# A decoder step whose prologue is reordered: loads on three semaphores, and the first x tiles worked between the memory slabs

**Trace summary.** The page is one execution under the profiler, slowest core; times in us unless marked ns, Lnnn a source line. Parts: engine busy times, 40 slices in busy tenths (PEclk is TensorE's granted clock), DMA queues, the critical chain, the costliest instruction groups (busy, mean ns, idle before and its releaser), DMA issues.

```text
span 3600.5 us, 49357 instructions
## 1 busy us (share of the span) xinstructions
PE 3433.0 (95%) x17978; PEld 2758.6 (77%) x17978; DVE 2157.6 (60%) x3400; ACT 1470.1 (41%) x2774; POOL 1855.3 (52%) x2298
## 2 busy tenths in 40 slices
PE   6899999999999999889999999999999999999998
PEld 5588778887778877777777887777777788778886
DVE  4375535677766524587667653456666665346666
ACT  3533435334563434333455344333335534343333
POOL 0365336666556153556556524455555662446664
PEclk9899999999999999999999999999999999999998
DMA  5220223364331122543433122222223312223332
GB/s 176 88 77 25 89 64 100 95 152 125 110 94 53 54 82 59 187 155 120 135 100 100 41 93 72 65 77 82 82 83 106 100 42 71 82 69 103 98 96 77
DMA packets 445695, 331.15 MB, mean 92 GB/s; under 512 B 18756, under 2 KB 404686, under 8 KB 442614
## 3 DMA queue, kind: packets, MB, share of 16 engines
q1 hardware_dynamic: 445454, 328.00, 29.7%
HBM read 306.43 MB, written 21.73 MB: 91 GB/s over the span
## 4 chain that ended last, share of the span: by engine, by line
PE 74%; DVE 18%; issue 3%; ACT 2%; DMA 2%; SPq 1%; DVEq 0%; POOL 0%; ACTq 0%
PE psum L764 70%; PE psum L768 3%; DVE xT L1874 2%; DVE ws L1874 2%; DVE gka L1874 1%; DVE kkn_y L1877 1%; DVE sev L2668 1%; DVE xlo L1874 1%; DMA wraw<-in_w_up 1%; DVE ffn_at L1877 1%; PE psum L964 1%; DVE stage L1874 1%; DVE cl L2370 0%; ACT ffn_at L1354 0%; DVE ffn_at L1874 0%
## 5 line engine op out<-in xcount | busy, mean ns | idle before, releaser
L650 POOL TENSOR_TENSOR wlo<-wraw,whi 128x256 fp32r<-128x256 f32 x1856 | 1661.4, 926 | 1520.1 <-ACT whi L1354 1516.7
L1354 ACT ACTIVATE whi<-wraw 128x1024 fp32r<-128x1024 f32 x472 | 499.5, 1058 | 1261.1 <-PE psum L764 1130.9
L764 PE MATMUL psum<-raw_hi,whi 128*128 128x512 f32 x1680 | 668.0, 398 | 13.2 <-ACT whi L1354 13.0
L764 PE MATMUL psum<-raw_lo,whi 128*128 128x512 f32 x1680 | 661.0, 393 | 0.0
L764 PE MATMUL psum<-xhi,whi 128*128 128x512 f32 x1344 | 543.1, 404 | 22.3 <-DVEq L2427 12.1
L764 PE MATMUL psum<-xlo,whi 128*128 128x512 f32 x1344 | 527.1, 392 | 0.0
L1877 DVE SCALAR_TENSOR_TENSOR ffn_at<-ffn_at,fcw 128x512 f32<-128x512 f32 x320 | 358.4, 1120 | 203.7 <-ACT ffn_at L1354 198.0
L764 PE MATMUL psum<-raw_hi,wlo 128*128 128x512 f32 x1680 | 417.3, 389 | 0.0
L1874 DVE TENSOR_TENSOR xT<-xT,psum 128x512 f32<-128x512 f32 x416 | 285.9, 687 | 180.5 <-PE psum L764 136.7
L764 PEld LDWEIGHTS psum<-raw_hi,whi 128*128 128x128 f32 x1680 | 317.3, 189 | 92.1 <-ACT whi L1354 14.3
L764 PEld LDWEIGHTS psum<-raw_lo,whi 128*128 128x128 f32 x1680 | 317.4, 189 | 68.5 <-issue 1.7
(11 more groups left out here) (344 smaller groups left out, 4738.7 us busy)
## 6 DMA issues: line engine op xcount, KB each, us to landing
wraw<-in_w_up SPq DMA_DIRECT2D x176, 512.0 KB, 3.8
wraw<-in_w_in SPq DMA_DIRECT2D x104, 512.0 KB, 3.9
wraw<-in_w_down SPq DMA_DIRECT2D x88, 512.0 KB, 3.6
wraw<-in_w_out SPq DMA_DIRECT2D x32, 512.0 KB, 3.6
wraw<-in_wq SPq DMA_DIRECT2D x32, 512.0 KB, 3.6
wraw<-in_wo SPq DMA_DIRECT2D x32, 512.0 KB, 3.6
kkn_y<-in_x_prompt SPq DMA_DIRECT2D x4, 2048.0 KB, 10.8
xT<-xT_scratch SPq DMA_DIRECT2D x4, 2048.0 KB, 8.2
```

Of the source, the lines that this page charges most:

```text
L650: ins = e.tensor_tensor(wlo[i][:, k, :], wraw[i][:, k, :], whi[i][:, k, :].bitcast(F32), ALU.subtract)
L764: return e.matmul(out, lhsT, rhs, start=start, stop=stop)
L1354: return e.activation(out, src, func, **k)
```

**Timings so far.**

| | before |
|---|---|
| time, median of 3 runs | 3603.67 us (3601.93 to 3604.07) |
| profiled execution, its own time | 3602.21 us |
| span of that execution | 3600.5 us |
| PE busy | 3433.0 us, 95% of the span |
| DVE busy | 2157.6 us, 60% |
| ACT busy | 1470.1 us, 41% |
| POOL busy | 1855.3 us, 52% |
| chain that ended last | PE 74%, DVE 18%, issue 3%, ACT 2%, DMA 2% |

**Reference program.**

```python
def rmsnorm(x, g):
    return x * lax.rsqrt(jnp.mean(x * x, axis=-1, keepdims=True) + EPS) * g

mn    = rmsnorm(mem_prompt, norm_mem)        # 256 x 1024
mem_k = mn @ wk                              # 1024 x 1024
mem_v = mn @ wv

def layer(x, ...):                           # x: prompt 2048 x 1024, and 8 sample rows
    proj = rmsnorm(x, norm_mix) @ w_in
    y_a  = rwkv7_group(proj[:, :RWKV_COLS], ...)      # uses w2, a2, g2 (LoRA)
    y_b  = short_gated_conv(proj[:, RWKV_COLS:], ...)
    x = x + concat(y_a, y_b) @ w_out
    x = x + softmax_attention(rmsnorm(x, norm_x) @ wq, mem_k, mem_v) @ wo
    u, g = causal_dwconv3(rmsnorm(x, norm_ffn) @ w_up)
    x = x + (silu(g) * u) @ w_down
```

**Change tried.** The loads are counted on three semaphores instead of one: parameters on `ld`, sample rows and states on `ld_s`, LoRA matrices on `ld_lora`, which is waited for first inside block 0. The four first slabs are issued ahead of the sample loads, the LoRA matrices behind the first x block. PE transposes the memory tiles right behind the parameters, and the sample rows behind slab 0. DVE does the memory tiles first too, with the low parts of slabs 0 and 1 between them, and then the parameters' and sample rows' copies. The x tile k is transposed behind slab k (before: behind slab k + 10), its squares are summed during slabs 3 to 10, PE takes the statistics behind slab 11, and the normalised tiles are made and split from slab 14 on.

```diff
-NLD = len(PAR) + len(MU_RUNS) - 1 + 9
+NLD = len(PAR) + len(MU_RUNS) - 1
+        ld_s, ld_lora = sem("ld_s"), sem("ld_lora")
# SP
             for s in range(4):
                 mem_slab(s)
+            # ffn_conv_w, x_sample, state_shift, state_conv, state_ffn: moved from ahead of the slabs, on ld_s
             load_x(0)
+            # w2, a2, g2: moved from ahead of load_x, on ld_lora
# PE
             tr(psum[:, 4, 0:NPAR], xT[0:NPAR, 0, 0:P]).then_inc(fullV[4], 1)
-            ... transposes of ffn_conv_w, of the sample rows and of state_ffn, banks 5, 6, 7
             e.wait_ge(v2p, c(v2p))
             for k in range(KT):      # transposes of the memory tiles
...
+            def sample_tiles():
+                e.wait_ge(ld_s, c(ld_s, 16 * 6))
+                ... those transposes, the second group of bank 7 behind DVE's copy of the first
             for s in range(16):
                 mem_slab(s)
-                if s == 1:
+                if s == 0:
+                    sample_tiles()
+                    e.wait_ge(xin_ready, c(xin_ready, 16))
+                if s == 2:
                     sample_stats()
+                if s < KT:
+                    x_tile(s)
+                if s == 11:
+                    stats()
...
-                    e.wait_ge(xin_ready, c(xin_ready, 16))
-                if s >= 10:
-                    x_tile(s - 10)
-            x_tile(6)
-            x_tile(7)
# ACT
             for s in range(2, 16):
                 mem_hi(s)
-                if s == 3:
+                if s == 4:
                     sample_stats()
-                if s >= 12:
-                    x_tile(s - 12)
+                if s < 2 + KT:
+                    x_tile(s - 2)
+                if s == 13:
+                    stats()
+                if s >= 14:
+                    for j in range(2):
+                        split_x(2 * s - 28 + j)
             for j in range(2):
                 e.wait_ge(slab_done[j], c(slab_done[j]))
                 split_w(j)
-            for k in range(4, KT):
-                x_tile(k)
+                for t in range(2):
+                    split_x(4 + 2 * j + t)
...
-                    stats()
-                    for k in range(KT):
-                        split_x(k)
# DVE
+            # the scaling of mem and the loop over the eight memory tiles: moved ahead of omu, nkk, oka, fcw, xs, sconv, sffn
-            mem_lo(0)
-            mem_lo(1)
             for k in range(KT):
...
                 if before is not None:
                     lo(before, NMEM)
+                if k in (2, 4):
+                    mem_lo(k // 2 - 1)
                 before = k
             lo(before, NMEM)
+            acc_start()
...
+            def first_tile(k):
+                stt(stage[:, k % 2, :], xT[:, k, :], pcol("norm_mix", k), psum[:, 5, :]).then_inc(st_ready, 1)
+                e.wait_ge(st_ready, c(st_ready))
             for s in range(2, 16):
                 mem_lo(s)
-                if s == 3:
+                if s == 4:
                     sample_norm("norm_mix")
                     sample_ready()
...
-                    acc_start()
-                if s >= 14:
-                    acc_add(s - 14)
-            mem_rows(3)
+                if 3 <= s < 3 + KT:
+                    acc_add((s - 3) % 2)
+                if s == 10:
+                    e.sem_inc(v2p, 1)
+                if s == 14:
+                    e.wait_ge(a2v, c(a2v))
+                    first_tile(0)
+                    first_tile(1)
+                    lo(0)
+            for k in range(2, KT):
+                if k == 6:
+                    mem_rows(3)
+                first_tile(k)
+                lo(k - 1)
+            e.sem_inc(free[5], 1)
+            lo(KT - 1)
...
-                    for k in range(2, KT):
-                        acc_add(k % 2)
-                    stats()
-                    normalise("norm_mix")
```

More of the change, by code:

```diff
@@ L352, in _ @@
                 e.dma_start(xT[r:r + k, 0, 0:P], src).then_inc(ld, 16)
[L353 to L359, removed]
             def mem_slab(s):
@@ L369, in _ @@
                 mem_slab(s)
-            e.dma_start(lora_wa[0:64, :], I["w2"][0]).then_inc(ld, 16)
-            e.dma_start(lora_wa[64:128, :], I["a2"][0]).then_inc(ld, 16)
-            e.dma_start(lora_g[:, :], I["g2"][0]).then_inc(ld, 16)
+            fw = I["ffn_conv_w"][0].rearrange("t (j p) -> (t j) p", p=P)
+            e.dma_start(xT[:, 1, 0:P], fw[0:P, :]).then_inc(ld_s, 16)
+            e.dma_start(xT[0:4, 2, 0:P], fw[P:3 * 2 * NF, :]).then_inc(ld_s, 16)
+            e.dma_start(first[0:B, 0:D], I["x_sample"][:, 0, :]).then_inc(ld_s, 16)
+            e.dma_start(first[B:2 * B, 0:D], I["state_shift"][0]).then_inc(ld_s, 16)
+            e.dma_start(first[0:2 * B, D:D + RW], I["state_conv"][0].rearrange("b r c -> (b r) c")).then_inc(ld_s, 16)
+            e.dma_start(zr[0:2 * B, 0:2 * FFN], I["state_ffn"][0].rearrange("b r c -> (b r) c")).then_inc(ld_s, 16)
             def load_x(b):
@@ L558, in _ @@
             load_x(0)
+            e.dma_start(lora_wa[0:64, :], I["w2"][0]).then_inc(ld_lora, 16)
+            e.dma_start(lora_wa[64:128, :], I["a2"][0]).then_inc(ld_lora, 16)
+            e.dma_start(lora_g[:, :], I["g2"][0]).then_inc(ld_lora, 16)
             for s in range(4, 16):
@@ L892, in x_tile @@
                 ins.then_inc(fullA[bk], 1)
+            def sample_tiles():
+                e.wait_ge(ld_s, c(ld_s, 16 * 6))
+                e.wait_ge(free[5], c(free[5]))
+                tr(psum[:, 5, 0:P], xT[:, 1, 0:P])
+                tr(psum[:, 5, P:P + 4], xT[0:4, 2, 0:P]).then_inc(fullV[5], 1)
+                e.wait_ge(free[6], c(free[6]))
+                for k in range(KT):
+                    tr(psum[:, 6, 16 * k:16 * k + 16], first[:, k * P:(k + 1) * P])
+                for k in range(4):
+                    ins = tr(psum[:, 6, 128 + 16 * k:144 + 16 * k], first[:, D + k * P:D + (k + 1) * P])
+                ins.then_inc(fullV[6], 1)
+                for g in range(2):
+                    e.wait_ge(free[7], c(free[7]))
+                    for m in range(22):
+                        a = (22 * g + m) * P
+                        ins = tr(psum[:, 7, 16 * m:16 * m + 16], zr[0:16, a:a + P])
+                    ins.then_inc(fullV[7], 1)
             for s in range(16):
                 mem_slab(s)
-                if s == 1:
+                if s == 0:
+                    sample_tiles()
+                    e.wait_ge(xin_ready, c(xin_ready, 16))
+                if s == 2:
                     sample_stats()
+                if s < KT:
+                    x_tile(s)
+                if s == 11:
+                    stats()
                 if s == 9:
@@ L1233, in one_block @@
             def one_block(b, last):
-                if b == 0:
-                    stats()
                 def lora(a):
@@ L1253, in one_block @@
                         e.wait_ge(v2p, c(v2p))
+                        if b == 0:
+                            e.wait_ge(ld_lora, c(ld_lora, 48))
                         lora(slice(64, 128))
@@ L1913, in stats @@
                 e.wait_ge(a2v, c(a2v))
[L1915 to L1921, removed]
             def bc8(ap):
@@ L1963, in _, with mem_lo @@
             e.sem_inc(free[4], 1)
+            e.wait_ge(a2v, c(a2v))
+            e.reciprocal(sm[:, 4:6], sm[:, 2:4]).then_inc(vch, 1)
+            e.wait_ge(vch, c(vch))
+            for t in range(2):
+                e.tensor_scalar(mem[:, t, :], mem[:, t, :], sm[:, 4 + t:5 + t], None, ALU.mult).then_inc(vch, 1)
+                e.wait_ge(vch, c(vch))
+            e.sem_inc(v2p, 1)
+            def mem_lo(s):
+                i = s % 2
+                e.wait_ge(hi_ready[i], c(hi_ready[i]))
+                c.skip(lo_ready[i], 1)
+                tt(wlo[i][:, :, :].rearrange("p a c -> p (a c)"), half_slab[s % 4],
+                   whi[i][:, :, :].rearrange("p a c -> p (a c)").bitcast(F32), ALU.subtract).then_inc(lo_ready[i], 1)
+                c.skip(slab_done[i], 1)
+            before = None
+            for k in range(KT):
+                bk = 4 + k % 4
+                e.wait_ge(fullV[bk], c(fullV[bk]))
+                e.tensor_scalar(stage[:, k % 2, 0:NMEM], psum[:, bk, 0:NMEM], pcol("norm_mem", k), None, ALU.mult).then_inc(vch, 1)
+                e.wait_ge(vch, c(vch))
+                e.sem_inc(free[bk], 1)
+                e.sem_inc(st_ready, 1)
+                if before is not None:
+                    lo(before, NMEM)
+                if k in (2, 4):
+                    mem_lo(k // 2 - 1)
+                before = k
+            lo(before, NMEM)
+            acc_start()
             e.tensor_scalar(omu[:, :], pcol("mu_shift", 0, NRW), -1.0, 1.0, ALU.mult, ALU.add).then_inc(vch, 1)
```

**Estimate beforehand.** The prediction took TensorE's path to bound the kernel, with its order fixed in the first 114 us. It summed 5 + 14 = 19 us saved, 2 more if the clock stays up, and expected 3583.5 us, 3577 to 3593.

**Effect.** Run time went down by 0.6%.

The kernel got faster: 3580.32 us (median of 4 runs, 3579.12 to 3582.07) against 3602.8 us for the kernel before (median of 4 runs, one of them new), 22.5 us less. The ratio is 0.994, with a 95% interval of 0.9924 to 0.9956. The prediction was 3583.5 us, with a range from 3577 to 3593.

The account below looks back on a forecast made before the run.

Parts of the forecast that it names:

- All of the gain is on TensorE's path, since nothing else bounds block 0: Prologue and block 0: the whole predicted saving, 19 us and 2 more if the clock stays up, shortens TensorE's path.
- The split of the semaphores lets slab 0 start near 18 us: Kernel start: with separate semaphores the memory tiles begin near 10 us, so the first memory slab can start near 18.
- Most of this lead is not kept: Behind slab 0: sample transposes wait for VectorE's eight memory tiles; slab 1 at 33, slab 2 at 36 us, 11 ahead.
- Two more x tiles, the wait for the statistics bank (2.5 us) and a late last slab (2 us) take back 6: Within the memory slabs: these three cost 6 us of the 11 us lead, so the slabs end near 85 us.
- Behind the slabs 8 us instead of 22 up to the last normalised tile, 14 gained: After the last slab: squares, statistics and first tiles are already done, leaving some 8 us instead of 22; 14 gained.
- 2 us more if the clock stays up: Prologue: a further 2 us beyond the 19 if TensorE's granted clock does not drop.
- The sum: Whole prologue: 5 + 14 = 19 us saved, and 2 more if the clock stays up.
- The way to a slower end, TensorE held at the 0.50 clock through the slabs: Memory slabs: stops for banks hold the 0.50 clock, 16 x 2.79 more, less 19, gives 3629 us; slower 0.03.

**Why the prediction was right, and which of its terms were off.**

The kernel became 22.5 us faster (3602.8 to 3580.3 us), and the forecast was 20. The main cause is idle time taken off TensorE in the prologue, in two places that were measured apart. The first: TensorE's first transpose waits 8.8 us, for the parameters, and no longer 22.2 us, for a LoRA matrix that is used much later, and the first memory slabs are loaded sooner. With this wait put back, and the loads issued as before, the changed kernel took 3593.2 us, 12.9 more; how much of it each of the two carries was not measured. The second: the x tiles, statistics and first normalised tiles are worked under the memory slabs. Without it the changed kernel took 3589.1 us, 8.8 more. Either part by itself made the kernel faster, by 14.0 us (the start) and 9.75 us (the x work).

Point by point:

- *All of the gain is on TensorE's path, since nothing else bounds block 0.* Right for what follows: behind the prologue the same 17598 matmuls took 3480.5 us before and 3480.9 us after, so what the prologue saved stayed gained. Within the changed prologue TensorE is not all of the path: up to 27.4 us and from 73.3 to 86.7 us the chain that ended last runs mostly over loads, ScalarE and VectorE.
- *The split of the semaphores lets slab 0 start near 18 us.* Right: 18.04 us, against 38.76 us before. The reason is right in the main: with one wait for all the small loads, issued as before, the changed kernel started slab 0 at 31.3 us. The forecast named only the split; that the first slabs are also issued ahead of the sample loads, and were there some 4 us sooner (ScalarE rounds the second from 12.9 us on, 17.0 us with the loads issued as before), is a part of it that it left out.
- *Most of this lead is not kept, since the sample transposes stand behind slab 0 and wait there for VectorE; slab 1 at 33 and slab 2 at 36 us.* Right, with slab 1 at 30.6 and slab 2 at 35.5 us. The lead shrinks from 20.7 us at slab 0 to 11.9 us at slab 2, where 11 were foretold.
- *Two more x tiles, the wait for the statistics bank (2.5 us) and a late last slab (2 us) take back 6.* The mechanism was right and the sizes too large: the bank cost 1.5 us, the last slab 1.2 us, and the lead fell by 4.7 us, from 11.9 to 7.2. This is the term that was mis-sized. The slabs end 7.2 us earlier, and 5 were put into the sum.
- *Behind the slabs 8 us instead of 22 up to the last normalised tile, 14 gained.* Nearly right. From the slabs' last matmul to the first matmul of the eighth tile it took 23.7 us before (89.77 to 113.43) and 10.5 us after (82.58 to 93.11): 13.1 gained. The forecast took 112.4 us for the last tile; that is the seventh, the eighth starts at 113.4. And it had not seen that the first sample slab of block 0 waits for the bank of the last memory rows, 3.7 us. To cut that wait alone gains nothing: with VectorE's copy of these rows put earlier (one run) it was 1.0 us, and TensorE took up the eighth tile 1.4 us sooner, at 91.7 us, when VectorE had just delivered it. But the clock then fell later, 1.7 us were lost between that tile and the second slab of w_in, and the slab started 0.3 us later, not sooner.
- *2 us more if the clock stays up.* The clock did not stay up: it was at 0.50 from 86 to 92 us. The 2.0 us came all the same, by another way than foretold, and in so far by luck: the clock was back before the matmuls of the low parts and the second slab. From the eighth tile to that slab's first full matmul it took 4.9 us before and 2.9 us after.
- *The sum.* 7.2 + 13.1 + 2.0 = 22.3 us in the trace, where the forecast had 5 + 14, and half of 2 for the clock. So of the 2.3 us between them 2.2 are the mis-sized term, and the other two differences, 0.9 less and 1.0 more, cancel.
- *The way to a slower end, TensorE held at the 0.50 clock through the slabs.* It did not come about: from 40 to 80 us the granted clock was 1.00. The 1.5 us for the bank and the 1.2 us ahead of slab 15 did not lower it.

The Trainium skill, in "Perfetto Trace Analysis", section "Optimization Strategy", says that a kernel with several regimes may gain by interleaving them, and that one looks for the gaps of the contended engine and for what its semaphore waits for. The runs here agree: interleaving alone gave 9.75 us, and the shorter wait for the loads, with their new order, another 12.9.

**What to carry to other kernels.**

A semaphore that counts many loads makes the first user wait for the last of them: count apart what is needed at different times, issue first what is needed first, and look at the name of the load that ended the wait. Work of the next stage that needs little of the bound engine fits between the steps of this one, at the price of some new waits for banks and buffers (here 2.7 us within the slabs, and an x tile or two). Before a wait is cut, look at what the engine would do next, at which pace, and when another engine delivers to it: here 2.7 us less of one wait brought the last tile forward by 1.4 us, to where VectorE set the pace, and the clock took that back.

**What the runs showed of the hardware.**

TensorE's clock has two levels in these rows, 1.00 (2.4 GHz) and 0.50 (1.2 GHz). In the kernel after it fell while TensorE stood idle, from 83 to 86.7 us. The windows show the fall within 85 to 86 us (columns as above):

```profile
83.00:84.00 1.00, 0.00 (x0) 0.00 (x0) 0.96 (x3) 1.00 (x2) 0.37 (x1) 1.00 0.00 0
...
85.00:86.00 1.00, 0.00 (x0) 0.00 (x0) 0.97 (x2) 1.00 (x2) 1.00 (x2) 0.71 0.00 0
86.00:87.00 1.00, 0.32 (x8) 0.35 (x12) 0.86 (x2) 0.32 (x1) 1.00 (x3) 0.50 0.00 0
```

What I had not expected is the fall in the kernel with the earlier copy. There TensorE never stood still that long: from 83.6 us on it worked, with gaps of 0.4 to 1.1 us before each of the last four tiles. The clock held at 1.00 until 91 us, and was then at 0.50 just when the tiles were all there:

```profile
87.50:90.00 2.50, 1.33 (x4) 0.46 (x4) 2.46 (x4) 1.83 (x3) 1.60 (x3) 1.00 0.19 77
...
91.00:92.00 1.00, 0.59 (x3) 0.28 (x2) 0.66 (x1) 0.00 (x0) 1.00 (x2) 0.87 1.08 442
92.00:93.00 1.00, 1.00 (x3) 0.81 (x4) 0.00 (x0) 0.00 (x0) 0.25 (x1) 0.50 0.97 344
```

The eight matmuls of the low parts took 3.14 us there, against 1.98 us at the full clock in the whole change. With the eighth tile's own two matmuls, at the half clock as well, that is where the 1.4 us went that the earlier copy had won. Why the clock fell there isn't shown.

In the kernel after, matmuls of 512 columns start 0.43 us apart at the half clock (88.28, 88.71, 89.14 us) and 0.23 us apart at the full one (92.42, 92.65, 92.88 us), each with its load of weights. The Trainium skill, in "TensorE: Matmul & The Clock Gate", section "Wait — 56ns, not 53.3ns?", gives 426.7 ns and 215.7 ns from start to start for matmuls of 512 columns back to back, at the half and the full clock. The trace agrees at the half clock; at the full one it shows about 0.23 us, and the measurement decides.
